# A gated pooling and retention block on 8 cores: a new order of nearly all stages, norms in four steps, and two input tiles in other buffers

## The diff under test

- The list `STEPS` is rearranged almost everywhere, and so are the weight loads and the work on ScalarE and VectorE that follow it.
- Tiles 0 and 1 of x land in the raw weight buffers 2 and 3; the loads that use these buffers next wait until the tiles are used.
- The copies of the own tokens times the gain (`own_n`) move from GpSimd to ScalarE, after each split of x from tile 2 on.
- TensorE makes 2 more products with ones once the first piece of x is in, and 3 more once it is split.
- The norm of the retention output is four steps of its own per part (`o_sq`, `o_norm`), and the addition of epsilon to the sums of squares moves from GpSimd to VectorE, as does that of the final norm.
- The units of `g_b` stand at other places: between sums, and between the transposes of the retention output.

```diff
+OWN_ORDER = (2, 3, 0, 4, 1, 5, 6, 7)
 STEPS = [
...
-    ("ahead", 4), block("w_a", 1), ("take", 4), block("r_gate", 0), ("scores", 5), ("scores", 6), ("take", 5),
-    ("decay", 2), ("split_s", 0), block("r_gate", 1, 0, 1), ("rope", 3, 1), ("split_s", 1), block("r_gate", 1, 1, 4),
-    ("scores", 7), ("take", 6), ("ahead", 3), ("take", 7), ("split_s", 2), block("r_gate", 2, 0, 1), ("decay", 3),
...
-    block("sum_x", 0), block("sum_x", 1), ("ahead", 6), block("sum_x", 2), block("values", 0), block("values", 1),
-    block("sum_x", 3), block("sum_x", 4), block("g_b", 0, 1, 2), block("values", 2), ("ahead", 6), block("sum_x", 5),
-    block("values", 3), ("ahead", 5), block("g_b", 0, 2, 3), ("ahead", 2), block("g_b", 0, 3, 4), block("values", 4),
-    block("sum_x", 6), block("values", 5), block("sum_x", 7), block("values", 6), block("values", 7), ("o_norm", 0),
-    block("g_b", 1, 0, 1), ("yb_turn", 0), ("yb_turn", 1), block("g_b", 1, 1, 2), block("w_b", 0, 0, 1),
-    block("g_b", 1, 2, 3), ("yb_turn", 2), block("g_b", 1, 3, 4), ("residual", 0), ("yb_turn", 3),
-    block("w_b", 0, 1, 8), block("w_b", 1), ("m_turn", 0), ("m_turn", 1), block("w_o", 0),
...
+    block("w_a", 1), block("r_gate", 0, 0, 3), ("scores", 5), ("take", 4), ("take", 5), block("r_gate", 0, 3, 4),
+    ("decay", 2), ("keys", 3, 1, 1), ("ahead", 4), ("rope", 3, 1), block("r_gate", 1, 0, 1), ("split_s", 0),
+    ("scores", 6), ("take", 6), block("r_gate", 1, 1, 2), ("ahead", 3), block("r_gate", 1, 2, 4), ("split_s", 1),
+    ("scores", 7), ("ahead", 3), ("split_s", 2), block("r_gate", 2), ("take", 7), ("decay", 3),
+    block("r_gate", 3, 0, 2), ("split_s", 3), block("g_b", 0, 0, 1), block("r_gate", 3, 2, 4), block("sum_x", 0),
+    block("g_b", 0, 1, 2), block("sum_x", 1), block("values", 0), block("values", 1), block("sum_x", 2),
+    block("sum_x", 3), ("ahead", 7), block("sum_x", 4), ("ahead", 6), block("values", 2), block("values", 3),
+    block("sum_x", 5), block("values", 4), block("sum_x", 6), block("g_b", 0, 2, 4), ("ahead", 2), block("values", 5),
+    block("sum_x", 7), block("values", 6), block("values", 7), ("o_sq", 0), ("o_sq", 1), ("o_norm", 0), ("o_sq", 2),
+    ("o_norm", 1), ("o_sq", 3), ("o_norm", 2), ("o_norm", 3), ("yb_turn", 0), ("ahead", 3), ("yb_turn", 1),
+    block("g_b", 1, 0, 2), ("yb_turn", 2), block("g_b", 1, 2, 3), ("yb_turn", 3), block("g_b", 1, 3, 4),
+    block("w_b", 0), block("w_b", 1), ("m_turn", 0), ("residual", 0), ("m_turn", 1), ("ahead", 2), block("w_o", 0),
 ]
...
+        x_from = [raw[2 + k] if k < 2 else x_raw[:, k, :] for k in range(KT)]
...
+                if n in (2, 3):
+
+                    sp.wait_ge(own_n_s, OWN_ORDER.index(n - 2) + 1)
+                    sp.wait_ge(x_lo_s, 2 * (n - 1))
...
+            for ready, value, n in ((x_in[0], 16, 2), (x_hi_s, 1, 3)):
+
+                pe.wait_ge(ready, value)
+                for _ in range(n):
+                    nc.tensor.matmul(turn[0][:, 0:P], ones[:], ones[:], start=True, stop=True)
             first_keys()
...
+                if k >= 2:
+                    for own in (k, k - 3) if k in (3, 4) else (k,):
+                        copy(own_n[:, own, :].rearrange("p (g t) -> p g t", t=SPAN),
+                             x_from[own].rearrange("p (g t) -> p g t", t=TOK)[:, :, 0:SPAN],
+                             gain[:, own:own + 1]).then_inc(own_n_s, 1)
...
-            pool.wait_ge(gains_in, 16)
-            for n, (k, first, last) in enumerate(X_PIECES):
-
-                pool.wait_ge(x_in[n], 16)
-                own = x_raw[:, k, first:last].rearrange("p (g t) -> p g t", t=TOK)[:, :, 0:SPAN]
-                to = own_n[:, k, first // TOK * SPAN:last // TOK * SPAN].rearrange("p (g t) -> p g t", t=SPAN)
-                nc.gpsimd.tensor_scalar(to, own, gain[:, k:k + 1], None, ALU.mult).then_inc(own_n_s, 1)
...
+                elif name == "o_sq":
+                    dve.wait_ge(o_eps_s, 1)
+                    dve.wait_ge(o_sq, i + 1)
+                    nc.vector.tensor_tensor(o_ms[:, i:i + 1], o_ms[:, i:i + 1], o_eps[:], ALU.add).then_inc(o_ms_s, 1)
```

More of the change, by code:

```diff
@@ L100 @@
 STEPS = [
[L101 to L110, removed]
@@ L111 @@
-    block("a_gate", 1, 2, 4), block("g_a", 0), ("po_turn", 1), block("mix", 0), ("take", 3), ("decay", 1),
-    ("rope", 2, 1), ("keys", 3, 0, 0), block("mix", 1), ("keys", 3, 1, 0), ("ya_turn", 0), block("g_a", 1, 0, 2),
-    ("scores", 4), ("keys", 3, 0, 1), ("rope", 3, 0), block("g_a", 1, 2, 4), block("w_a", 0), ("keys", 3, 1, 1),
-    ("ahead", 4), block("w_a", 1), ("take", 4), block("r_gate", 0), ("scores", 5), ("scores", 6), ("take", 5),
-    ("decay", 2), ("split_s", 0), block("r_gate", 1, 0, 1), ("rope", 3, 1), ("split_s", 1), block("r_gate", 1, 1, 4),
@@ L116 @@
-    ("scores", 7), ("take", 6), ("ahead", 3), ("take", 7), ("split_s", 2), block("r_gate", 2, 0, 1), ("decay", 3),
-    block("r_gate", 2, 1, 4), block("r_gate", 3, 0, 3), ("split_s", 3), block("g_b", 0, 0, 1), block("r_gate", 3, 3, 4),
-    block("sum_x", 0), block("sum_x", 1), ("ahead", 6), block("sum_x", 2), block("values", 0), block("values", 1),
-    block("sum_x", 3), block("sum_x", 4), block("g_b", 0, 1, 2), block("values", 2), ("ahead", 6), block("sum_x", 5),
-    block("values", 3), ("ahead", 5), block("g_b", 0, 2, 3), ("ahead", 2), block("g_b", 0, 3, 4), block("values", 4),
@@ L121 @@
-    block("sum_x", 6), block("values", 5), block("sum_x", 7), block("values", 6), block("values", 7), ("o_norm", 0),
-    block("g_b", 1, 0, 1), ("yb_turn", 0), ("yb_turn", 1), block("g_b", 1, 1, 2), block("w_b", 0, 0, 1),
-    block("g_b", 1, 2, 3), ("yb_turn", 2), block("g_b", 1, 3, 4), ("residual", 0), ("yb_turn", 3),
-    block("w_b", 0, 1, 8), block("w_b", 1), ("m_turn", 0), ("m_turn", 1), block("w_o", 0),
+    ("own", 0), ("wk", 1, 0), ("rope", 0, 0), ("keys", 1, 0, 0), ("wk", 1, 1), ("ahead", 3), ("own", 1),
@@ new lines @@
+    ("keys", 1, 1, 0), ("rope", 0, 1), ("stat", 8), ("stat", 9), block("q", 0), ("ahead", 2), ("spread", 0),
+    ("q_rope", 0), block("q", 1), ("q_rope", 1), ("q_turn", 0), ("keys", 1, 0, 1), ("q_turn", 1), ("hn_rs", 0),
+    ("stat", 5), ("window", 0), ("stat", 0), ("pool", 0), ("stat", 6), ("scores", 0), ("ahead", 1), ("window", 1),
+    ("keys", 1, 1, 1), ("scores", 1), block("a_gate", 0, 0, 3), ("stat", 2), ("stat", 7), ("wk", 2, 0), ("rope", 1, 0),
+    ("wk", 2, 1), block("a_gate", 0, 3, 4), block("a_in", 0), ("ahead", 3), ("keys", 2, 0, 0), ("window", 2),
@@ new lines @@
+    ("pool", 1), ("stat", 4), ("pool", 2), ("window", 3), block("a_in", 1), ("rope", 1, 1), ("stat", 3), ("stat", 1),
+    ("pool", 3), block("a_in", 2), ("keys", 2, 1, 0), block("a_in", 3), ("take", 0), ("keys", 2, 0, 1), ("take", 1),
+    ("wk", 3, 0), block("a_gate", 1, 0, 1), ("ahead", 0), ("wk", 3, 1), ("keys", 2, 1, 1), block("a_gate", 1, 1, 2),
+    ("po_turn", 0), ("scores", 2), ("po_turn", 1), ("take", 2), ("rope", 2, 0), block("a_gate", 1, 2, 4), ("scores", 3),
+    ("ahead", 4), block("mix", 0), block("mix", 1), ("decay", 0), ("keys", 3, 0, 0), ("rope", 2, 1),
@@ new lines @@
+    block("g_a", 0, 0, 3), ("take", 3), ("keys", 3, 1, 0), ("ya_turn", 0), block("g_a", 0, 3, 4), block("g_a", 1),
+    ("rope", 3, 0), ("scores", 4), ("keys", 3, 0, 1), block("w_a", 0, 0, 3), ("decay", 1), block("w_a", 0, 3, 4),
+    block("w_a", 1), block("r_gate", 0, 0, 3), ("scores", 5), ("take", 4), ("take", 5), block("r_gate", 0, 3, 4),
+    ("decay", 2), ("keys", 3, 1, 1), ("ahead", 4), ("rope", 3, 1), block("r_gate", 1, 0, 1), ("split_s", 0),
+    ("scores", 6), ("take", 6), block("r_gate", 1, 1, 2), ("ahead", 3), block("r_gate", 1, 2, 4), ("split_s", 1),
@@ L344, in build @@
         o_eps_s, o_sq, o_rs_s, o_s, merged_s = sem("o_eps_ready"), sem("o_sq"), sem("o_rstd"), sem("o_gated"), sem("merged_ready")
+        o_ms_s, y_ms_s = sem("o_mean_with_eps"), sem("y_mean_with_eps")
         y_sq, y_rs_s, y_gain = sem("y_sq"), sem("y_rstd"), sem("y_times_gain")
@@ L445, in _ @@
                     k, first, last = X_PIECES[n]
-                    sp.dma_start(x_raw[:, k, first:last], x_turned[k][:, first:last]).then_inc(x_in[n], 16)
+                    sp.dma_start(x_from[k][:, first:last], x_turned[k][:, first:last]).then_inc(x_in[n], 16)
                 else:
@@ L760, in split_x @@
                     act.wait_ge(gains_in, 16)
-                copy(x_hi[:, k, first:last], x_raw[:, k, first:last], gain[:, k:k + 1]).then_inc(x_hi_s, 1)
+                copy(x_hi[:, k, first:last], x_from[k][:, first:last], gain[:, k:k + 1]).then_inc(x_hi_s, 1)
+                if k >= 2:
[3 more added lines that the diff above has]
+                             gain[:, own:own + 1]).then_inc(own_n_s, 1)
             def split_first_wk(n):
@@ L768, in split_own @@
             def split_own(n):
-                act.wait_ge(own_n_s, len(X_PIECES) - KT // 2 * (1 - n))
+                act.wait_ge(own_n_s, KT if n else OWN_ORDER.index(1) + 1)
```

(30 more changed lines are left out.)

## The computation

```python
h = rms_norm(x, norm_in)
a_in, a_gate, q, k, v, r_gate, g_a, g_b = split(h @ w_in)   # 1024,1024,1024,1024,2048,2048,1024,1024
ya = pool_mixer(a_in, w_pool, pool_scale) * silu(a_gate)    # trailing means of 2/4/8/16 minus the token
ya = ya @ w_a
yb = retention(rotary(q), rotary(k), v) * silu(r_gate)      # decayed scores, per-head RMS norm
yb = yb @ w_b
merged = sigmoid(g_a) * ya + sigmoid(g_b) * yb
out = rms_norm(x + merged @ w_o, norm_out)
```

## Where the time went without the edit

| what | before |
|---|---|
| median of 3 runs | 329.37 us |
| the profiled execution's own time | 328.08 us |
| its span, slowest of 8 cores (321.4 to 326.5) | 326.5 us |
| TensorE busy | 303.8 us, 93% |
| VectorE busy | 226.8 us, 69% |
| ScalarE busy | 171.8 us, 53% |
| GpSimd busy | 22.7 us, 7% |
| read from memory | 76.98 MB, 237 GB/s over the span |
| share of TensorE in the chain that ended last | 83% |

### One profiled run, no edit

One profiled execution on the slowest core, in us unless ns is written; L12 is line 12 of the kernel. 1 busy time (PEld: TensorE's weight loads), 2 busy tenths in 40 slices (PEclk: granted clock), 3 DMA queues, 4 the chain that ended last, 5 costly groups with the idle time before them and its releaser, 6 DMA issues.

```text
span 326.5 us, 4706 instructions; the slowest of 8 cores (321.4 to 326.5 us)
## 1 busy us (share of the span) xinstructions
PE 303.8 (93%) x1438; PEld 252.7 (77%) x1438; DVE 226.8 (69%) x243; ACT 171.8 (53%) x239; POOL 22.7 (7%) x38
## 2 busy tenths in 40 slices
PE   6699996999999999999999979999999997999893
PEld 6588785788888888888888867899978875677672
DVE  0575886889782249493893979785766568799792
ACT  2763527262313456416173974865566558487472
POOL 0571100000000310000000000000000004000001
PEclk9699999799999999999999996999999999999998
DMA  4999847748479975599367994999999999860001
GB/s 95 351 290 285 298 127 266 254 150 305 134 248 334 292 247 172 195 279 336 129 209 246 287 291 183 279 326 338 328 347 332 310 310 354 305 234 2 0 0 65
DMA packets 22632, 77.81 MB, mean 238 GB/s; under 512 B 2640, under 2 KB 3152, under 8 KB 22608
## 3 DMA queue, kind: packets, MB, share of 16 engines
q1 hardware_dynamic: 22000, 76.06, 71.2%
q0 software_dynamic: 320, 1.18, 1.1%
q10 hardware_dynamic: 288, 0.27, 0.2%
HBM read 76.98 MB, written 0.52 MB: 237 GB/s over the span
## 4 chain that ended last, share of the span: by engine, by line
PE 83%; DVE 6%; ACT 3%; issue 3%; DMA 2%; POOL 0%; POOLq 0%; ACTq 0%; DVEq 0%; SPq 0%
PE pair L473 12%; PE pair L474 11%; PE pair L475 11%; PE proj L473 10%; PE proj L475 9%; PE proj L474 9%; PE turn L640 5%; PE proj L555 4%; PE turn L474 3%; PE turn L473 3%; PE turn L475 3%; ACT ring_hi L733 3%; DVE ring_lo L954 2%; DMA x_raw<-in_x_turned 2%; PE turn L624 2%
## 5 line engine op out<-in xcount | busy, mean ns | idle before, releaser
L954 DVE TENSOR_TENSOR ring_lo<-w_raw,ring_hi 128x1024 fp32r<-128x1024 f32 x50 | 60.0, 1221 | 35.1 <-ACT ring_hi L733 33.9
L733 ACT ACTIVATE ring_hi<-w_raw 128x1024 fp32r<-128x1024 f32 x50 | 52.1, 1058 | 38.1 <-DMA w_raw<-in_wstream 13.0
L473 PE MATMUL pair<-x_hl,wk_hi 128*128 128x512 f32 x128 | 52.3, 409 | 4.1 <-DVE x_hl L957 4.1
L474 PE MATMUL pair<-x_hl,wk_hi 128*128 128x512 f32 x128 | 51.0, 398 | 0.0
L475 PE MATMUL pair<-x_hl,wk_lo 128*128 128x512 f32 x128 | 50.8, 397 | 0.0
L473 PE MATMUL proj<-ring_hi,own_hi 128*128 128x512 f32 x96 | 40.7, 424 | 2.6 <-DVE ring_lo L954 2.5
L475 PE MATMUL proj<-ring_hi,own_lo 128*128 128x512 f32 x96 | 39.1, 407 | 0.0
L474 PE MATMUL proj<-ring_lo,own_hi 128*128 128x512 f32 x96 | 39.0, 406 | 0.0
L954 DVE TENSOR_TENSOR ring_lo<-raw_pooled,ring_hi 128x1024 fp32r<-128x1024 f32 x24 | 28.9, 1221 | 6.9 <-ACT ring_hi L733 6.2
L733 ACT ACTIVATE ring_hi<-raw_pooled 128x1024 fp32r<-128x1024 f32 x24 | 25.0, 1060 | 14.3 <-PE proj L475 11.3
L473 PEld LDWEIGHTS pair<-x_hl,wk_hi 128*128 128x128 f32 x128 | 24.7, 193 | 9.8 <-issue 4.8
(11 more groups left out here) (130 smaller groups left out, 515.4 us busy)
## 6 DMA issues: line engine op xcount, KB each, us to landing
w_raw<-in_wstream SPq DMA_DIRECT2D x65, 512.0 KB, 6.8
raw_pooled<-in_wstream SPq DMA_DIRECT2D x23, 512.0 KB, 6.7
raw_x<-in_wstream SPq DMA_DIRECT2D x15, 512.0 KB, 14.8
w_raw<-in_x_rows SPq DMA_DIRECT2D x10, 512.0 KB, 6.0
raw_keys<-in_wstream SPq DMA_DIRECT2D x10, 512.0 KB, 13.1
x_raw<-in_x_turned SPq DMA_DIRECT2D x6, 512.0 KB, 12.3
raw_x<-in_x_cols SPq DMA_DIRECT2D x3, 512.0 KB, 12.1
decay<-in_decays POOLq DMA_DIRECT2D x4, 288.0 KB, 5.6
```

Source lines behind the costliest of these rows:

```text
L473: nc.tensor.matmul(dst, a_hi, b_hi, start=first, stop=False)
L474: nc.tensor.matmul(dst, a_hi, b_lo, start=False, stop=False)
L733: return nc.scalar.activation(dst, src, ACT.Copy, scale=scale)
L954: return nc.vector.tensor_tensor(dst, src, hi.bitcast(F32), ALU.subtract)
```

## Measured

New time over old: 0.9567, so faster.

The changed kernel takes 314.92 us (median of 5 runs) against 329.37 us before. The ratio is 0.9567, 95% interval 0.953 to 0.9604: 14.4 us less, where 3.8 us less was forecast. Of one later experiment (three edits) the profile has four cores at a disturbed clock, so its rows are taken from the other four.

A forecast was written before the change was run, and what follows sets the result against it. The kernel was taken as bound by TensorE, busy 303.8 of 326.5 us, with only idle and half-speed time to win. 329.4 - 2.3 - 2.0 - 0.5 + 1.0 = 325.6 us, range 321.0 to 329.6.

The forecast's parts named there:

- I count minus 2.0: Middle, around 190 to 210 us: of 6 us of key rotation wait and low clock, 2.0 us would be won.
- the discount: Middle: next stretches have DMA share 1.05 at 342 GB/s, so TensorE, arriving earlier, would partly wait for weights.
- The reason given for the gain: Middle: the new order puts scores 7 behind more gate units, so most of 6 us may go.
- minus 0.5: Smaller stall near 56 us: the change would win 0.5 us there.
- minus 2.3: Start: five ones products keep the clock, against a 2.9 us loss, perhaps delaying the first product 0.4 us; 2.3 us won.
- New stalls of 1.0 that a new order brings: No place named: the new order would add 1.0 us of stalls.
- zero in sum: End: about 2.2 us idle at the norms, later g_b units cover the 1.39 us wait; no net change.
- The way to the slower side: Norms' idle time drops the clock, late weights cost more, the middle wins nothing: 331 us; chance of slower 0.17.
- 2.9 feared: Slower case, at the norms: 2.2 us idle drops the clock as at the start, plus 2.9 us.
- the late weights: Slower case: weights let in later behind x tiles 0 and 1 and the late last keys cost 2.5 us more.

The follow-up runs named there:

- three edits: The kernel before with one weight unit split earlier, the last key rotation earlier, and the new order from the norms to the end: 320.21 us, ratio 0.9762.

## Afterwards

### Why the prediction was wrong

The forecast was 325.6 us, from 321.0 to 329.6; the time is 314.92 us. The direction was right, and its size was missed by almost four times: 3.8 us of gain forecast, 14.4 measured.

**The main cause.** The new order of the stages makes almost all of the gain. The kernel before with the new order alone takes 314.66 us against 328.37, 13.7 us less; with all the other edits and the old order it takes 327.57, 0.8 us less. The amount of work is the same (76.98 MB read, VectorE busy 226.8 and 227.0 us). What went is idle time of TensorE, and time at half speed behind it: on the slowest core TensorE's busy time fell from 303.8 to 298.7 us for the same products, and the rest of the span from 22.7 to 14.2 us.

**How the order does it.** ScalarE and VectorE work through one list in turn. An operation that TensorE needs soon can stand in their queue behind a split that waits for TensorE itself. Before, this cost 2.7 us at 194 us (the last key rotation) and 2.5 us near 54 us (a weight unit behind the rotation of q). With the rotation alone moved two places up the list, the kernel took 323.61 us, 4.8 us less. With one weight unit alone split earlier, it took 325.81 us, 2.3 us less by the ratio. With both, and the new order from the norms to the end, it took 320.21 us. The remaining 5 us or so to the changed kernel come with the rest of the new list and the other edits; 2.8 of them lie between the first sum and the first transpose of the retention output, and no run splits them further.

**Point by point.** In medians of the 8 cores, at the same work (the wait for the norm, which the prediction counts to the end, lies in the third row of what was measured):

| part | forecast gain, us | measured, us |
|---|---|---|
| start and the stall near 54 us | 2.3 and 0.5 | 3.1 |
| from there to the first sum | 2.0 | 5.8 |
| sums and values | -1.0 (new stalls, placed nowhere) | 1.4 |
| from the first transpose of the retention output to the end | 0 | 3.0 |

- *The middle: "I count minus 2.0."* This is the step that failed by the most. The stall and its low clock were found and priced right, at about 6 us; the stretch around it gained 5.8 us. Wrong was the discount, that a weight stream at a DMA share of 1.05 would take the gain back. With only the stall taken out, the time from the first sum to the end stayed 106.79 us (106.78 before) although it began 4.3 us earlier. The stretches from 210 to 230 us of that run show a DMA share of 1.00 and 1.01 beside a TensorE that is busy 10.00 of 10 us, so a full stream alone did not make TensorE wait. ScalarE waited as long for weights to split in the changed kernel as before (13.4 and 13.0 us). During the stall itself the share was 0.76 and 0.79, so the stream had room. The reason given for the gain was right only in part: eight gate units stand ahead of the last scores in both lists; what changed is that the rotation comes ahead of the first split of the scores and of one more gate unit, so that four units, in place of three, run between it and the last scores. The Trainium skill, "DMA: Bandwidth & Descriptors", section "Where 436 GB/s comes from", gives about 358 GB/s as one core's limit of memory traffic; the busiest stretch of 10 us on the profiled core of the kernel before shows 342 GB/s, but those of two other kernels here show 362 (key rotation moved) and 365 (all edits but the order), so what was measured went a little above that figure.
- *The stall near 54 us: "minus 0.5."* A mis-sized term. From the 97th key product to the first q transpose the changed kernel wins 3.1 us. The wait of 2.5 us alone was larger than the term, and the clock of the two stretches after it (0.90 and 0.93 on the profiled core) added 1.7 us to it.
- *The start: "minus 2.3."* Too large, and it hid the error of the stall near 54 us: the two terms together, 2.8 us, met the measured 3.1 by luck. The 97th key product starts at 33.4 us in both kernels. The price was read on one core, with a clock of 0.66 from 10 to 20 us; on four of the 8 cores the clock was 1.00 there before too. Without the five products with ones the 97th key product starts at 34.3 us, 0.9 us later, and the whole kernel took 315.33 us, 0.4 us more than with them, within the intervals.
- *"New stalls of 1.0 that a new order brings."* They came at about that size: 0.5 us at 52 us, and 0.7 us for a transfer at 82 us on the profiled core. Left out were the waits in the sums and values that the new order takes away, 0.8, 0.45 and 0.45 us in the kernel before. Of the 2.8 us won between the first sum and the first transpose of the retention output, 1.4 us is a moved unit. The waits of that stretch, with the longer one for the norm, fell by 0.7 us; what makes the other 0.7 us is open.
- *The end: "zero in sum."* The idle time at the norms was well foreseen (2.2 us forecast, 1.82 measured), and so was the wait of 1.39 us that the later `g_b` units cover. Left out was the wait of 1.48 us for the merged half, now 0.61 us; in the new list the residual products stand between the two transposes. From the first transpose to the end the kernel is 1.6 us shorter, with one unit of 1.4 us more in it, although half speed behind the norms came as a new cost.
- *The way to the slower side.* Its terms, with the gains at the start and near 54 us kept, add up to 332.0 us and not 331. Part of its mechanism was real: after the 1.82 us of idle time at the norms the clock of 260 to 270 us fell to 0.83 on the profiled core, and fell on five of the 8 cores. At 0.17 of 10 us that is 1.7 us where it came, against 2.9 feared; the late weights were not seen.

### What to carry to other kernels

When several engines follow one list, look at each idle time of the main engine for the queue behind it: is the late operation itself late, or does it stand behind one that waits for the main engine? Here moving one entry two places won 4.8 us, the idle time and the low clock after it, for one new wait of 1.0 us. Don't discount such a gain for a saturated DMA queue unless the trace shows an engine on the path waiting for a transfer. And read a cost at the start on all cores before pricing it.

### What the runs showed of the hardware

Waits of 1.8 us and more could cost TensorE its full clock. After the wait of 1.82 us at the norms, products of 512 columns ran with starts 0.43 us apart (the level of 1.2 GHz) from 263.2 to 266.1 us, against 0.23 us else. But the same wait gave both outcomes. After the 2.7 us for the key rotation the clock fell on all 8 cores in each of the three kernels that keep this wait. After the 2.5 us near 54 us it fell on six of the 8 cores in the kernel before, on six where only the key rotation moved, and on two in the changed kernel with the old order. After the 1.8 us at the norms it fell on five of 8 in the changed kernel, on five in the kernel before with the new order, and on one in the changed kernel without the five products with ones. Where one unit is split earlier the wait near 54 us is 1.1 to 1.2 us, and the clock stayed at 1.00 on all 8. So shortening a wait by half can win more than the half. What decides between the outcomes at the same wait, no run here shows. The Trainium skill, "TensorE: Matmul & The Clock Gate", section "What's actually happening", says that the engine's default is throttled and that activity releases it. The start agrees with it in the main: from 10 to 20 us the clock was below 1.00 on four and three of the 8 cores in the two kernels with the five products with ones, and on four (the kernel before), six, seven, eight and eight in five kernels without them.
